# Forming the next stage's split x tiles during the outputs of the stage before

### Which function is being tuned?

```python
def rmsnorm(x, g):
    x32 = x.astype(jnp.float32)
    y = x32 * lax.rsqrt(jnp.mean(x32 * x32, axis=-1, keepdims=True) + EPS)
    return (y * g.astype(jnp.float32)).astype(x.dtype)

def swiglu(xn, w_in, w_out):
    a, b = jnp.split(xn @ w_in, 2, axis=-1)
    return (jax.nn.silu(a) * b) @ w_out
...
    for layer in range(DEPTH):
        if layer == N_A_LAYERS:
            rows, win = shared_kv_rows(x, kv_norm, kv_w, k_norm, pos)
            ...
        x = x + 0.5 * swiglu(rmsnorm(x, ffn_norm[layer, 0]), ffn_w_in[layer, 0], ffn_w_out[layer, 0])
        if layer < N_A_LAYERS:
            mix, s = retention(rmsnorm(x, ret_norm[layer]), ...)
        else:
            mix = nsa_mixer(rmsnorm(x, nsa_norm[j]), ...)
        x = x + mix
        x = x + 0.5 * swiglu(rmsnorm(x, ffn_norm[layer, 1]), ffn_w_in[layer, 1], ffn_w_out[layer, 1])
```

### Which lines change?

In the stages marked SQUARED (ret, ffn1, kv, nsa, ffn3) the high and low parts of an x tile, its square and the sum of squares are formed as soon as the stage before has added that tile's output. The loops over output tiles are written out there. The first pair of weight blocks is then taken one block after the other. Tiles of x for kv and nsa lie in other memory, and the window and sample tiles of nsa no longer share memory with the prompt's. In ffn0, ffn1 and ffn3 the drains of the first two pairs, the splits of the following weight blocks and the sums of x are put in another order; in ffn0 the first pair's banks are copied unscaled and scaled later.

```diff
@@ sbuf tiles
+KV_SHARED = max(2 * KT * NT, NPG * 512 + 2 * G * 256 + 2 * 256 + 4 * 4 * NC_S + 2 * (SB + 1) * NC_S)
...
+SUMS = (5, 7, 6, 4)
...
@@ norm_act
-                high(act, xh, g0, 0)
-                if m in SQUARED:
-                    act.wait_ge(free[1], F1[s])
-                    square(act, m, KT - 1, 1, sq[:, 1, :])
-                    high(act, xh, g0, 1)
-                    split_high(act, U0[s] + 1, 1, UA)
-                for k in range(2 if m in SQUARED else 1, KT):
+                for k in range(KT):
                     high(act, xh, g0, k)
...
+        def ahead_act(act, m, k):
+
+            xh, _, g0 = ahead_tiles(m)
+            if k == KT - 1:
+                square(act, m, k, k % 2, sq[:, k % 2, :])
+                high(act, xh, g0, k)
+            else:
+                high(act, xh, g0, k)
+                square(act, m, k, k % 2, sq[:, k % 2, :] if k else r[:, :])
+
+        def ahead_dve(dve, m, k):
+
+            xh, xl, g0 = ahead_tiles(m)
+            if k:
+                add_square(dve, m, k, k % 2)
+            low(dve, m, xh, xl, g0, k)
...
@@ norm_dve
-            for k in range(KT):
-                low(k)
+            for k in range(0 if m in SQUARED else KT):
+                low(dve, m, xh, xl, g0, k)
...
-                if m in SQUARED and k == 0:
-                    add_square(dve, m, KT - 1, 1)
-                if m in SQUARED and k == 1:
-                    split_low(dve, U0[STAGES[m]] + 1, 1, UA)
@@ first_pair_pe
+            if m in SQUARED:
+                for slot in range(2):
+                    take_block(pe, u + slot, slot, uses[slot])
+                    for k in range(KT):
+                        if slot == 0 and k == 5:
+                            mean_pe(pe, m)
+                        if slot == 0:
+                            pe.wait_ge(xn_ready, 8 * m + k + 1)
+                        mm = passes(pe, 2 * slot, slot, k * P, hi[:, k, :], lo[:, k, :], k == 0, k == KT - 1)
+                    mm.then_inc(w_used, 1)
+                return
@@ ffn_act
+            if not plain and m in SQUARED:
+                weighted(0, 3)
             norm_act(act, n, m, xh, G_FFN + 8 * f)
...
                 def outs(i, more=True):
-                    if more:
-                        split_high(act, o0 + 2 + 2 * i, 0, UB if more == 2 else UA)
-                    end = h and m + 1 in SQUARED
...
+                    for k in range(2):
+                        if more:
+                            split_high(act, o0 + 2 + 2 * i + k, k, UB if more == 2 else UA)
+                        if h and m + 1 in SQUARED:
                             act.wait_ge(free[k], (f0, f1)[k] + c + i + 1)
+                            ahead_act(act, m + 1, 2 * i + k)
...
-                        pair(0, UA)
-                        for k in range(KT):
-                            act.activation(yf[:, k, :], x[:, k, :], ACT.Copy,
-                                           scale=gain[:, G_FFN + 8 * f + k:G_FFN + 8 * f + k + 1]
-                                           ).then_inc(y_ready, 1)
-                        pair(1, UA)
+                        if m == 0:
+                            raw_act(act)
+                        split_high(act, ub + 2, 0, UA)
+                        weighted(3 if m in SQUARED else 0, KT)
+                        silu(0)
+                        split_high(act, ub + 3, 1, UA)
+                        silu(1)
+                        split_high(act, ub + 4, 0, UA)
+                        split_high(act, ub + 5, 1, UA)
...
+        def raw_act(act):
+
+            act.wait_ge(w_used, 1)
+            act.activation(wide(sg_s[:, :]), bank2(0), ACT.Copy).then_inc(free[0], 1)
+            act.wait_ge(w_used, 2)
+            act.activation(wide(hf_s[:, :]), bank2(2), ACT.Copy).then_inc(free[1], 1)
...
@@ ffn_dve
-                        if h and m + 1 in SQUARED and not (isinstance(i, int) and 2 * i + k < 2):
-                            add_square(dve, m + 1, 2 * i + k - 1, 1 - k)
+                        if h and m + 1 in SQUARED and 2 * i + k:
+                            ahead_dve(dve, m + 1, 2 * i + k - 1)
...
-                        pair(0, UA)
+                        if m == 0:
+                            dve.wait_ge(free[0], 1)
+                            dve.tensor_tensor(sg[:, :], sg[:, :], r[:, :], ALU.mult).then_inc(raw_scaled, 1)
+                            split_low(dve, ub + 2, 0, UA)
+                            x_sum(dve, run, 5)
+                            dve.wait_ge(free[1], 1)
+                            dve.wait_ge(sg_ready, 1)
+                            cv.link(dve.tensor_tensor(hf[:, :], sg[:, :], hf[:, :], ALU.mult))
+                            split_h(0)
+                        else:
+                            gate(0)
+                            split_low(dve, ub + 2, 0, UA)
+                            x_sum(dve, run, 5)
+                            up(0)
+                        split_low(dve, ub + 3, 1, UA)
+                        x_sum(dve, run, 7)
+                        gate(1)
+                        split_low(dve, ub + 4, 0, UA)
+                        x_sum(dve, run, 6)
+                        x_sum(dve, run, 4)
+                        up(1)
+                        split_low(dve, ub + 5, 1, UA)
+                        half_roots(dve, cv)
                         for p in (7, 5, 6, 3):
                             weight_sum(dve, run, p, 0)
-                        pair(1, UA)
-                        for p in (7, 5, 6, 4):
-                            x_sum(dve, run, p)
@@ ret_act, last head
-                if more or i < 3:
-                    split_high(act, u0 + 12 + 2 * more + i, i % 2, UA)
-                for k in range(0 if more else 2 - i // 3):
+                split_high(act, u0 + 12 + 2 * more + i, i % 2, UA)
+                for k in range(0 if more else 2):
                     act.wait_ge(free[k], (a0, a1)[k] + (5, 4)[k] + i)
-                    square(act, 2, 2 * i + k, k, sq[:, k, :] if i or k else r[:, :])
+                    ahead_act(act, 2, 2 * i + k)
@@ ret_dve, last head
-                    if not more and 2 * i + k > 1:
-                        add_square(dve, 2, 2 * i + k - 1, 1 - k)
+                    if not more and 2 * i + k:
+                        ahead_dve(dve, 2, 2 * i + k - 1)
...
+            if not more:
+                ahead_dve(dve, 2, KT - 1)
@@ nsa_act, nsa_dve: likewise
```

More of the change, by code:

```diff
@@ L263, in trunk_program @@
             with ExitStack() as s:
+                with ExitStack() as s2:
+                    xh_k = sb(s2, "xh_k", [P, KT, NT], F32R)
+                    xl_k = sb(s2, "xl_k", [P, KT, NT], F32R)
+                with ExitStack() as s2:
+                    pg1 = sb(s2, "cmp_pages_1", [P, NPG, 512])
+                    xp = sb(s2, "cmp_prompt", [P, 2, G, 8, 32])
+                    p1 = sb(s2, "cmp_next", [DH, 2, 256])
+                    hid = sb(s2, "cmp_hidden", [DH, 2, 4, NC_S])
+                    hge = sb(s2, "cmp_gelu", [DH, 2, 4, NC_S])
+                    ck = sb(s2, "kc_raw", [P, SB + 1, 2 * NC_S])
+                sb(s, "kv_x_and_pages", [P, KV_SHARED])
                 kraw = sb(s, "kv_raw", [P, 8, NT])
@@ L270, in trunk_program @@
                 cb = sb(s, "cmp_bias", [DH, 2, 2])
[L271 to L279, removed]
-            with ExitStack() as s:
[L281 to L290, removed]
+                pages_in = [pg0, pg1]
+            with ExitStack() as s:
                 with ExitStack() as s2:
@@ L307, in trunk_program @@
                     ls = sb(s2, "att_gates", [P, 2, 2])
[L308 to L319, removed]
+                kw = sb(s, "k_window", [P, 2, WIN])
+                vw = sb(s, "v_window", [P, 4, 256])
+                ps_ = sb(s, "sample_probs", [P, 1088 + 576])
+                qb = sb(s, "q_of_batch", [P, 2, 2, 64])
+                pcs = sb(s, "past_probs_cmp", [P, SB, NC_S])
+                new_v = sb(s, "new_values", [P, 2, 256])
+                drop = sb(s, "dropped_block", [P, SB, NSEL])
+                dtmp = sb(s, "block_choice", [P, 2, SB, 14])
+                cst = sb(s, "past_cmp_stats", [P, 3, SB])
+                sst2 = sb(s, "sample_stats", [P, 16])
+                oa = sb(s, "sample_o", [P, SB, DH])
+                q = sb(s, "q_T", [P, KT, NT])
+                gt = sb(s, "gates", [P, 5, 48])
+                gs = sb(s, "sample_gates", [P, SB, 3])
+                kp = sb(s, "k_pages", [P, NPG, 2, PAGE])
+                cmask = sb(s, "cmp_mask", [P, 2, 4, NC_P])
+                smask = sb(s, "new_key_mask", [P, SB, 64])
+                wmask = sb(s, "window_mask", [P, 8])
+                iot = sb(s, "block_numbers", [P, 14])
+                ovl = sb(s, "overlap", [NC_S, 14])
+                vp = sb(s, "v_pages", [P, NPG, 256])
         def over_resting(t, rows, k):
@@ L409, in trunk_program @@
```

(122 more changed lines are left out.)

### Where does the old version spend its time?

The page is one execution under the profiler, slowest core; times in us unless marked ns, Lnnn a source line. Parts: engine busy times, 40 slices in busy tenths (PEclk is TensorE's granted clock), DMA queues, the critical chain, the costliest instruction groups (busy, mean ns, idle before and its releaser), DMA issues. The chain is left out here.

```text
span 2954.5 us, 51830 instructions
## 1 busy us (share of the span) xinstructions
PE 2770.4 (94%) x20531; PEld 2546.7 (86%) x20531; DVE 1663.5 (56%) x2687; ACT 988.5 (33%) x1713; POOL 205.4 (7%) x298
## 2 busy tenths in 40 slices
PE   7999999999999899999999999999978867999999
PEld 7999998787878699999978999999955545899999
DVE  6848743636354677585532433335558843585783
ACT  5525432222212244253213221222235522353451
POOL 0000003212121000000001000000010022000000
PEclk9999999999999899999999999999969989999999
DMA  3232232424242322232326222222140055222222
GB/s 116 80 106 88 91 105 73 149 87 160 83 164 72 121 86 93 87 94 86 110 96 210 64 86 78 85 89 77 58 157 1 1 169 159 81 86 100 79 85 91
DMA packets 83175, 288.32 MB, mean 98 GB/s; under 512 B 10464, under 2 KB 18720, under 8 KB 82352
## 3 DMA queue, kind: packets, MB, share of 16 engines
q1 hardware_dynamic: 64224, 212.37, 23.0%
q0 software_dynamic: 18768, 73.42, 7.2%
HBM read 260.97 MB, written 33.16 MB: 100 GB/s over the span
## 5 line engine op out<-in xcount | busy, mean ns | idle before, releaser
L443 DVE TENSOR_TENSOR w_low<-w_staged,w_high 128x1024 fp32r<-128x1024 f32 (+1 forms) x220 | 303.8, 1381 | 421.0 <-ACT w_high L438 410.9
L438 ACT ACTIVATE w_high<-w_staged 128x1024 fp32r<-128x1024 f32 (+1 forms) x220 | 252.0, 1147 | 770.0 <-PE ps L560 633.9
L670 PE MATMUL ps<-xh_s,w_high 128*128 128x288 f32 x912 | 270.0, 296 | 1.9 <-issue 1.9
L672 PE MATMUL ps<-xl_s,w_high 128*128 128x288 f32 x912 | 269.2, 295 | 0.0
L674 PE MATMUL ps<-xh_s,w_low 128*128 128x288 f32 x912 | 268.5, 294 | 0.0
L560 PE MATMUL ps<-hh_s,w_high 128*128 128x288 f32 x1056 | 224.6, 294 | 4.2 <-DVE w_low L443 4.2
L560 PE MATMUL ps<-hl_s,w_high 128*128 128x288 f32 x1056 | 225.8, 295 | 0.0
L560 PE MATMUL ps<-hh_s,w_low 128*128 128x288 f32 x1056 | 224.8, 293 | 0.0
L672 PE MATMUL ps<-t_low,w_high 128*128 128x288 f32 x684 | 201.8, 295 | 0.0
L670 PE MATMUL ps<-t_high,w_high 128*128 128x288 f32 x684 | 201.6, 295 | 0.0
L674 PE MATMUL ps<-t_high,w_low 128*128 128x288 f32 x684 | 201.5, 295 | 0.0
(11 more groups left out here) (438 smaller groups left out, 6393.3 us busy)
## 6 DMA issues: line engine op xcount, KB each, us to landing
w_staged<-in_wa SPq DMA_DIRECT2D x210, 512.0 KB, 3.6
w_staged<-in_wb SPq DMA_DIRECT2D x64, 704.0 KB, 4.0
w_next_pair<-in_wa SPq DMA_DIRECT2D x60, 512.0 KB, 3.7
sample_state<-in_state POOLq DMA_DIRECT2D x32, 512.0 KB, 7.0
out_state_s<-sample_state POOLq DMA_DIRECT2D x32, 512.0 KB, 4.6
cmp_pages<-in_pages_cmp POOLq DMA_DIRECT2D x36, 256.0 KB, 4.6
cmp_pages<-in_pages_cmp SPq DMA_DIRECT2D x28, 256.0 KB, 4.6
k_pages<-in_pages_k SPq DMA_DIRECT2D x32, 128.0 KB, 3.3
```

What stands on the lines that cost most here:

```text
L438: act.activation(wh[:, slot, 0:size], wf[:, slot, 0:size], ACT.Copy).then_inc(hi_ready, 1)
L443: dve.tensor_tensor(wl[:, slot, 0:size], wf[:, slot, 0:size], wh[:, slot, 0:size].bitcast(F32), ALU.subtract).then_inc(lo_ready, 1)
L670: pe.matmul(ps[:, product_bank(p, j), 0:HALF], w_hi[:, cols], x_hi[:, k, :], start=(p in (1, 7, 2) and k == 0), stop=False, skip_group_che ...
L672: pe.matmul(ps[:, product_bank(p, j), 0:HALF], w_hi[:, cols], x_lo[:, k, :], start=False, stop=False, skip_group_check=True)
```

### What were the times without the change?

| | before |
|---|---|
| median of three | 2952.24 us (2951.91 to 2954.1) |
| profiled execution, its own time | 2956.15 us |
| its span | 2954.5 us |
| TensorE busy | 2770.4 us (94%) |
| VectorE busy | 1663.5 us (56%) |
| ScalarE busy | 988.5 us (33%) |
| granted TensorE clock, mean | 0.97 |

### Did it help?

Run time went down by 1.2%.

| | before | after |
|---|---|---|
| median | 2953.17 us (2951.91 to 2954.46, 4 runs) | 2917.7 us (2907.02 to 2920.56, 4 runs) |
| ratio | | 0.9877, 95% interval 0.9855 to 0.9898 |
| span of the profiled execution | 2954.5 us | 2918.9 us |
| granted TensorE clock, mean | 0.970 | 0.975 |

A forecast was written before the change was run, and what follows sets the result against it. TensorE, busy 94% of the span, was taken to bound the kernel. Savings of 15 + 12 + 9 + 3 = 39 us, less 5 for later losses, gave 2918 us, range 2902 to 2936.

The forecast's parts named there:

- 27 us for early tiles and their clock: Stage starts: about 15 us of TensorE waiting for x tiles goes, and 12 us of half-rate running goes with the gap.
- the split-weight waits: Last gated stage: TensorE's 4.5 us wait behind late roots vanishes as roots come about 6 us earlier; second alike; 9 us.
- the program's start: Start of the program: raw bank copies take activation and weight copy off the longest split-weight wait, 5.7 us; about 3 us.
- the 5 taken off: Discount of 5 us for what reappears in the retention outputs or as a later clock loss.
- About 15 us of waiting for the x tiles goes: Stage starts: tiles formed during the last outputs remove waits for low halves, except 12.5 us at the program's start.
- the added VectorE work: Output loops: about 1.6 us more VectorE work per tile; only the retention outputs, a tile every 3.2 us, are tight.
- The gap also costs clock: Four stage starts, not attention: the half-rate stretch goes with the gap, about 3 us each, 12 us.

### Why was the prediction right, and where it was not?

**The main cause.** TensorE, which bounds the kernel, no longer stands idle at the starts of stages (in order: ffn0, ret, ffn1, kv, ffn2, nsa, ffn3) and does not run at half clock behind the gaps. Equal matmuls of the two traces show 40.4 us saved there and in the first pairs of the gated stages, about 23 of them idle time, and 4.8 lost elsewhere. With the early x tiles alone the kernel took 2926.9 us, 25.1 less than before; with the new order of drains and weight splits alone 2939.4 us, 12.6 less; both together save 35.5 us.

The forecast of 2918 us met the measured 2917.7, and that closely it is luck. Summed as it was forecast, 27 us for early tiles and their clock came to 25.4 us, 9 for the split-weight waits to 10.3 at the second pairs, 3 for the program's start to 4.7, and the 5 taken off to 4.8; the misses cancel, and single executions of the changed kernel lie up to 13.5 us apart.

**About 15 us of waiting for the x tiles goes: right, but for ffn1.** The waits of 3.9, 3.4 and 3.1 us in the attention (nsa), key/value (kv) and retention (ret) stages vanished from the trace, and those of the gated stages fell from 17.5 to 13.0 us, all of it now at the program's start. Of these 15 us, 3.8 came back: in the retention outputs a tile falls due every 3.2 us, and VectorE also updates a sample state for 2.34 us there. TensorE waited 1.7 us longer for a drain and 2.1 us for the sum of squares. The prediction had named that spot as tight and given it a flat discount. It also put the added VectorE work at 1.6 us a tile, which is twice too much: the sum of squares (0.75 us) was formed there before too, and only the low part (0.81 us) is new. The row of the late drain, in the trace after, is the last of these:

```profile
1000.13 2.34 DVE L1482 SCALAR_TENSOR_TENSOR sample_state<-sample_state,ret_columns,ps 128x2048 f32<-128x2048 f32 x1
1002.39 0.75 DVE L459 TENSOR_TENSOR rstd<-rstd,squares 128x576 f32<-128x576 f32 x1
1003.05 0.81 DVE L551 SCALAR_TENSOR_TENSOR xl_s<-x,gain,xh_s 128x576 fp32r<-128x576 f32 x1
1003.78 0.75 DVE L1548 TENSOR_TENSOR x<-x,ps 128x576 f32<-128x576 f32 x1
```

The state update, and the sum and low part of the tile before, stand ahead of the drain that frees TensorE's bank. With the start of ffn1 left as before, the kernel took 2913.2 us, no more than with the whole change.

**The gap also costs clock, 3 us at four starts: right for three.** At ret, kv and ffn3 the half-rate stretches behind the gap are gone, and each start saved 3.7 to 3.8 us more than its waits (6.9, 7.1 and 7.1 us for 3.1, 3.4 and 3.3 us); at ffn1 one stretch went and another came with the wait for the mean. Holding TensorE about 4 us at each of the five starts, with no work moved, brought half rate back behind the gaps (0.48 instead of 0.27 us for a pair of matmuls) and cost 28.6 us; in its trace the starts lost 31 us, 22 of idle time and 9 of slow running. The page "TensorE: Matmul & The Clock Gate" of the Trainium skill (Part 1, "What's actually happening") says that a gate passes only part of the array's clock pulses, half of them by default, and that how many depends on how busy the engine has been recently. By that a gap can cost twice, and these traces agree, but not for every gap: at nsa the waits before, 3.9 us in all and 2.5 at most, left the granted clock at 1.00 in the 35 us around them, and one gap of 4.3 us there, in the held kernel, brought half rate.

**The split-weight waits stand behind the late roots and go with them, 9 us: right in size, wrong in its cause.** The roots are the square root and reciprocal of the mean, by which the products are scaled. This is the step that failed. Of the 4.5 us at ffn3 only 1.0 was behind the roots. The other 3.5 us, and 3.3 at ffn1, stood behind the sums of weight blocks for the pairs that follow: VectorE, whose instructions run in the order of the program in these traces, idled 6.9 us there for a load, and the drain that TensorE needed came after them. With the early tiles alone, and the roots thus as early, waits of 3.6 and 3.5 us remained. The new order, which drains the second pair before the sums, removed them and the half rate behind them, some 1.8 us each, which the forecast had put at nothing: 5.0 and 5.3 us in the trace. As the only change it saved 12.6 us, the program's start included. The waiting did go, but by another part of the change than the one forecast. The row names who waited for whom, w_low (the low part of the weights); it does not say why w_low was late, and VectorE's own idle time, 6.91 us in front of one instruction, stood in the trace before and was left out of the sum.

**The program's start, 3 us: somewhat more, 4.7 us.** The longest wait there fell from 5.7 to 3.4 us, as forecast from the raw copies; the second pair's drain gives the rest, as in the other two stages. The raw copies and the new order were never run apart, so this division is read from the traces alone.

**The 5 us taken off for later losses: about right, and only in part for its reasons.** Outside the starts and first pairs the trace after is 4.8 us slower. About 3 us of this is longer waiting. Some of it comes with the change: the largest row of the attention stage reads, before and after,

```profile
PE ps L2091 <- DVE probs L2201: 20.2, 38, 1.2
```

```profile
PE ps L2171 <- DVE probs L2281: 22.0, 40, 1.2
```

and it is 21.9 to 22.0 us in the four traces with early tiles, 20.2 and 20.3 in the two without; whether through the moved memory or otherwise stays open. The rest is half-rate stretches at other places. These shift between executions: in the variant with ffn1's start as before, whose later code is the same, fewer fell there and it gained 11.6 us. With one trace of each kernel, that this is chance is argued and not shown; a difference of some 5 us in the total cannot be laid to the code.

### What carries over to other kernels?

When a wait row names the last instruction before the wait, follow its engine back to that engine's own idle time before saying what will cure it: an engine that works in order and waits for a load holds every drain behind it (here 6.9 us of it cost TensorE 3.5), and moving that work behind the drains is a cure that shortening another path is not. Work moved from a stage's start into the stage before is nearly free where an output tile leaves the helper engines half idle (8.7 or 6.4 us for a tile), and bought next to nothing where the tile was short (3.2 us) and the helper had other duties. A gap removed from TensorE can be worth more than its length, here 6.9 and 7.1 us for 3.1 and 3.4 us of waiting at the starts of ret and kv, but 4.7 for 3.9 at nsa, where the clock had not fallen.

### What did the runs show of the hardware?

The same matmuls have two paces at full clock. In 1650 to 1750 us (ffn2, no waits) the changed kernel (columns: stretch, its length in us, busy PE, PEld, DVE, ACT and POOL with their counts, granted clock, DMA share, GB/s):

```profile
1650.00:1750.00 100.00, 100.00 (x752) 100.00 (x752) 40.73 (x48) 21.88 (x24) 0.00 (x0) 1.00 0.27 83
```

and the variant that holds TensorE at the starts:

```profile
1650.00:1750.00 100.00, 100.00 (x772) 100.00 (x771) 40.91 (x49) 21.61 (x24) 0.00 (x0) 1.00 0.29 84
```

A turn of the loop, 96 matmuls of 288 columns, took 12.80 us in five of the six traces and 12.48 in this one, 133 against 130 ns for a matmul, and 9.9 us over ffn2. This is enough to put that execution's span (2938.8 us) below its kernel's median of 2946.3 us. The instructions there are the same; what sets the pace stays open. It may be part of the spread of 13 us and more among executions of one kernel, but only one execution of each was traced. The page "TensorE: Matmul & The Clock Gate" of the Trainium skill (Part 1, "Wait — 56ns, not 53.3ns?") gives the spacing as columns over 2.4 GHz and about 2.5 ns, which makes 122.5 ns for 288 columns, an estimate; both measured paces are slower in this stream, where every matmul has a weight load of its own (20,531 of each); no run here shows whether that is the reason.
